# Forgetting heads: one block of scores per step, output products by quarters of banks, first keys transposed in the last query units

**Trace summary.** The page is one execution under the profiler, slowest core; times in us unless marked ns, Lnnn a source line. Parts: engine busy times, 40 slices in busy tenths (PEclk is TensorE's granted clock), DMA queues, the critical chain, the costliest instruction groups (busy, mean ns, idle before and its releaser), DMA issues.

```text
span 706.8 us, 9332 instructions; the slowest of 8 cores (691.7 to 706.8 us)
## 1 busy us (share of the span) xinstructions
PE 653.5 (92%) x3376; PEld 539.7 (76%) x3376; DVE 405.8 (57%) x774; ACT 310.6 (44%) x584; POOL 215.8 (31%) x223
## 2 busy tenths in 40 slices
PE   3699999999999997999999999999987998989895
PEld 1487676777887787978888888788885877878784
DVE  0774772644899975752410344943565778777423
ACT  2444852323532434542311343533455667668610
POOL 0000110123221243422321454663546414144400
PEclk9679999999999999999999999999996999999798
DMA  8989852553322235652341765544356142431501
GB/s 244 258 290 313 315 127 82 168 173 101 110 82 83 104 109 174 184 164 75 94 129 45 190 194 135 166 127 133 102 214 236 61 182 85 153 121 61 179 1 59
DMA packets 34305, 102.89 MB, mean 146 GB/s; under 512 B 4595, under 2 KB 6003, under 8 KB 30804
## 3 DMA queue, kind: packets, MB, share of 16 engines
q1 hardware_dynamic: 28468, 83.92, 38.3%
q0 software_dynamic: 5792, 18.39, 7.6%
HBM read 83.25 MB, written 19.04 MB: 145 GB/s over the span
## 4 chain that ended last, share of the span: by engine, by line
PE 65%; DVE 14%; DMA 9%; ACT 5%; issue 4%; POOL 2%; SPq 1%; ACTq 0%; DVEq 0%
PE ps L761 23%; PE ps L736 12%; PE ps L773 8%; PE ps L1906 4%; DVE conv L1364 3%; PE ps L1886 3%; PE ps L1956 3%; DMA ada_land<-in_w_ada 3%; PE ps L1921 3%; DVE conv L1360 2%; PE ps L716 2%; DMA land<-in_w_tiles 2%; PE ps L842 2%; DVE probs L2010 1%; DMA land<-in_w_groups 1%
## 5 line engine op out<-in xcount | busy, mean ns | idle before, releaser
L773 PE MATMUL ps<-h_second,ring 128*128 128x256 f32 (+2 forms) x528 | 81.0, 312 | 1.5 <-POOL ring L425 1.5
L773 PEld LDWEIGHTS ps<-h_second,ring 128*128 128x128 f32 x528 | 72.6, 188 | 8.4 <-issue 1.9
L761 PE MATMUL ps<-ring,h_second 128*128 128x512 f32 x288 | 71.7, 398 | 0.0
L2010 DVE TENSOR_TENSOR probs<-ps,probs 128x512 fp32r<-128x512 f32 x64 | 44.2, 690 | 46.4 <-ACT probs L2117 46.0
L761 PE MATMUL ps<-ring,h_first 128*128 128x512 f32 x288 | 70.1, 396 | 0.7 <-POOL ring L425 0.7
L761 PEld LDWEIGHTS ps<-ring,h_first 128*128 128x128 f32 x288 | 54.0, 188 | 14.2 <-POOL ring L425 1.1
L761 PEld LDWEIGHTS ps<-ring,h_second 128*128 128x128 f32 x288 | 53.1, 188 | 11.7
L2117 ACT ACTIVATE probs<-ps 128x512 fp32r<-128x512 f32 x64 | 37.9, 594 | 44.8 <-PE ps L1886 44.7
L584 POOL DMA_DIRECT2D scratch_v_m<-stag x14 | 11.4, 813 | 142.4 <-ACT stag L1000 142.4
L1000 ACT ACTIVATE stag<-ps 128x512 f32<-128x512 f32 x30 | 17.8, 597 | 83.3 <-PE ps L761 50.8
L736 PE MATMUL ps<-ring,h_first 128*128 128x512 f32 x192 | 53.2, 437 | 1.2 <-DVE h_first L1318 1.1
(11 more groups left out here) (260 smaller groups left out, 1332.7 us busy)
## 6 DMA issues: line engine op xcount, KB each, us to landing
land<-in_w_tiles SPq DMA_DIRECT2D x48, 256.0 KB, 3.4
xb<-in_xT SPq DMA_DIRECT2D x16, 512.0 KB, 8.7
ada_land<-in_w_ada SPq DMA_DIRECT2D x8, 1024.0 KB, 17.0
land<-in_w_groups SPq DMA_DIRECT2D x32, 256.0 KB, 3.7
pair<-scratch_g SPq DMA_DIRECT2D x8, 1024.0 KB, 4.9
x_rows<-in_x_rows SPq DMA_DIRECT2D x3, 2048.0 KB, 15.7
xb<-in_w_ada_gate SPq DMA_DIRECT2D x8, 512.0 KB, 4.9
scratch_k_f<-stag POOLq DMA_DIRECT2D x16, 256.0 KB, 2.8
```

What stands on the lines that cost most here:

```text
L761: ins = pe.matmul(bank, tokens(x, k, tok), piece[:, w, :], start=(k == 0 and x == 0 and w == 0), stop=(k == KT - 1 and x == 1))
L773: ins = pe.matmul(out, piece[:, w, k % 4 * P:(k % 4 + 1) * P], tokens(x, k, tok), start=(k == 0 and w == 0 and x == 0), stop=(k == KT - 1 ...
L2010: dve.tensor_sub(out_lo, ps[:, T_BANK + n % 2, :], hi.bitcast(F32)).then_inc(t_low, 1)
```

**Starting point.**

| what | value |
|---|---|
| time, three runs | 703.85, 720.0, 750.81 us; median 720.0 |
| profiled execution | 708.55 us, span of its slowest core 706.8 us |
| spans of the eight cores | 691.7 to 706.8 us, mean granted clock 0.959 to 0.980 |
| TensorE (PE) busy | 653.5 us, 92% |
| VectorE (DVE) busy | 405.8 us, 57% |
| ScalarE (ACT) busy | 310.6 us, 44% |
| chain that ended last | PE 65%, DVE 14%, DMA 9%, ACT 5%, issue 4% |
| PE on the output product (L1956) | x96, 26.4 us |
| DVE low half of the probabilities (L2010) | x64, 44.2 us busy, 46.4 us idle before it |

**Task.**

```python
fq = rms_norm(f_q.reshape(B, S, F_HEADS, F_DH), fox_qnorm_g[l])     # 8 forgetting heads x 64
fk = rms_norm(f_k.reshape(B, S, F_HEADS, F_DH), fox_knorm_g[l])
logf = log_sigmoid(f_f + b_fgate_f[l]);  F = cumsum(logf)
logits = einsum(q, k) / sqrt(d) + F[query] - F[key]                 # causal
y_f = (softmax(logits) @ v) * SiLU(f_z)
y_m = head_layer_norm(sigmoid(m_o) * mlstm(mq, mk, mv)) * SiLU(m_z) # 4 memory heads x 128
x = x + gate * (concat(y_m, y_f) @ w_out)                           # 1024 x 1024
```

**Change tried.** A score block leads its use by ten blocks (LEAD), so one block stands in every step and head u+2's first blocks begin before head u ends. The keys of pair 0 are transposed at the end of stage one, beside the query units QF+2 and QF+3, and two groups of pair 1 before the first step. The product with the values of a head's last step moves behind the next head's first transposes. The output product is cut in 32 quarters (contraction tile k, bank j) of three matmuls each: 21 are put beside steps from the seventh head's step 6 on, four beside the last head's closing chain, seven behind it; it starts in score banks as these come free. Exponentials, the split of the values and of the output weights take other steps, the first query split is allowed earlier, and the result is stored in four parts instead of two. What is computed is the same.

The core of the diff:

```diff
@@ -895,6 +901,19 @@
                 ins = pe.transpose(ps[:, SMALL_BANK, OWN + r * P:OWN + (r + 1) * P], hidden[:, r, :], ident)
             ins.then_inc(yt_psum, 1)
+        def first_keys(g):
+            if g == 0:
+                pe.wait_ge(kt_landed, 16)
+                pe.wait_ge(kw_ready, MEM_STEPS)
+            elif g == 1:
+                pe.wait_ge(c_sum, M_HEADS)
+            else:
+                pe.wait_ge(t_low, g - 1)
+            for j in range(4):
+                ins = pe.transpose(ps[:, T_BANK + g % 2, j * P:(j + 1) * P], kt_in[:, 4 * g + j, :], ident)
+            ins.then_inc(t_psum, 1)
         def memory_slot(s):
             if 1 <= s <= MEM_STEPS:
                 state(s - 1)
...
@@ -922,6 +941,8 @@
                 query_means(n - QF - 1)
             if n >= SLOT_0:
                 memory_slot(n - SLOT_0)
+            for g in FIRST_KEYS_AT.get(n, ()):
+                first_keys(g)
         query_means(PAIRS - 1)
         memory_slot(len(UNITS) - SLOT_0)
...
@@ -1146,6 +1167,13 @@
             act.activation(m_rstd[:, :], moments[:, :, 1], ACT.Ln, bias=eps[:, 0:1]).then_inc(m_log, 1)
             act.wait_ge(m_log, m + 1)
             act.activation(m_rstd[:, :], m_rstd[:, :], ACT.Exp, scale=-0.5).then_inc(m_root, 1)
+        def first_keys_high(g):
+            act.wait_ge(t_psum, g + 1)
+            if g == 0:
+                act.wait_ge(state_step, MEM_STEPS)
+                act.wait_ge(prep_done, M_HEADS)
+            act.activation(kf_first[0][:, g * NB:(g + 1) * NB], ps[:, T_BANK + g % 2, :], ACT.Copy).then_inc(t_high, 1)
         def memory_slot(s):
             halved = head_at(s, STATE_READ)
...
@@ -1584,6 +1614,11 @@
             dve.wait_ge(yt_psum, m + 1)
             dve.scalar_tensor_tensor(out=own[:, m, :], in0=ps[:, SMALL_BANK, OWN:], scalar=cols[:, C_MNORM + m:C_MNORM + m + 1],
                                      in1=own[:, ZM0 - QM0 + m, :], op0=ALU.mult, op1=ALU.mult).then_inc(ym_ready, 1)
+        def first_keys_low(g):
+            hi, lo = (part[:, g * NB:(g + 1) * NB] for part in kf_first)
+            dve.wait_ge(t_high, g + 1)
+            dve.tensor_sub(lo, ps[:, T_BANK + g % 2, :], hi.bitcast(F32)).then_inc(t_low, 1)
         def memory_slot(s):
             halved = head_at(s, STATE_READ)
...
@@ -1704,26 +1743,35 @@
     out_stored = [sem(f"out_stored{i}") for i in range(OT)]
     T_BANK, O_BANK, SMALL_BANK = 3, 5, 7
-    OUT_BANK = [0, 1, 2, 5]
+    OUT_BANK = [1, 2, 0, 5]
     STEPS = TT // 2
     S_BLOCKS = [(r, c) for r in range(OT) for c in range(TB)]
     PER_HEAD = len(S_BLOCKS)
     MAXED = PER_HEAD + OT
-    BESIDE = [(0, 1), (2,), (3,), (4,), (5,), (6,), (7,), ()]
-    EXPONENTIALS_AT = {3: (0, 0), 4: (0, 1), STEPS - 1: (1, 0)}
+    LEAD = PER_HEAD + 2
+    EXPONENTIALS_AT = {2: (0, 0), 4: (0, 1), 6: (1, 0)}
+    QUARTERS_AT = {(F_HEADS - 2, 6): 2, (F_HEADS - 2, 7): 2, **{(F_HEADS - 1, i): 3 if i == 5 else 2 for i in range(STEPS)}}
+    EARLY = [(0, 0), (0, 1), (0, 2), (1, 0), (1, 1), (1, 2), (2, 0), (2, 1), (0, 3), (1, 3), (2, 2), (2, 3)
+             ] + [(k, j) for k in range(3, KT - 2) for j in range(4)] + [(KT - 2, 0)]
+    LATE = [(KT - 1, 0), (KT - 2, 1), (KT - 1, 1), (KT - 2, 2), (KT - 1, 2), (KT - 2, 3), (KT - 1, 3)]
     def width_of(r, c):
         return NB if c < TB - 1 else PRE + (r + 1) * P - c * NB
-    USES = [("keys", 0, g) for g in range(4)]
+    AHEAD = 2
+    USES = [("keys", 0, g) for g in range(4)] + [("keys", 1, g) for g in range(AHEAD)]
     for _u in range(F_HEADS):
         for _i in range(STEPS):
             USES.append(("probs", _u, _i))
-            if _u % 2 == 0 and _u // 2 + 1 < PAIRS and _i % 2 == 1:
+            if _u % 2 == 0 and _u // 2 + 1 < PAIRS and _i % 2 == 1 and (_u or _i // 2 >= AHEAD):
                 USES.append(("keys", _u // 2 + 1, _i // 2))
     def use(kind, i, part):
...
@@ -1783,11 +1831,13 @@
             sp.wait_ge(one["stored"][s], stored_of(3 * TT))
         load_values(0)
         sp.dma_start(mask[:, :], a["masks"][:, MASK_QK, :]).then_inc(mask_landed, 16)
+        load_keys(1)
         for name in ("vector", "gpsimd"):
             sp.wait_ge(one["w_low_by"][name], sum(low_engine(w) == name for w in range(len(LOADS))))
         sp.dma_start(gate, scratch["gate"]).then_inc(gate_landed, 16)
         for n in range(1, PAIRS):
-            load_keys(n)
+            if n > 1:
+                load_keys(n)
             load_values(n)
             load_bias(2 * n)
             load_bias(2 * n + 1)
...
@@ -1797,11 +1847,12 @@
                 sp.wait_ge(s_used, MAXED * F_HEADS)
                 sp.dma_start(x_own[:, :, :], a["x_own"].rearrange("r p d -> p r d")).then_inc(x_landed, 16)
+        for j in range(4):
+            r, cut = j // 2, slice(j % 2 * NB, (j % 2 + 1) * NB)
+            sp.wait_ge(result_ready, j + 1)
+            sp.dma_start(out[r][:, cut], result[:, r, cut]).then_inc(out_stored[r], 16)
         for r in range(OT):
-            sp.wait_ge(result_ready, 2 * (r + 1))
-            sp.dma_start(out[r], result[:, r, :]).then_inc(out_stored[r], 16)
-        for r in range(OT):
-            sp.wait_ge(out_stored[r], 16)
+            sp.wait_ge(out_stored[r], 2 * 16)
     @block.gpsimd
     def _(pool):
...
@@ -1840,17 +1891,17 @@
             pool.tensor_tensor(out=wo[k][1][:, :], in0=late[:, k % 2, :], in1=wo[k][0][:, :].bitcast(F32), op=ALU.subtract
                                ).then_inc(wo_ready, 1)
+        pool.wait_ge(one["unit_done"], QF + 3)
+        split_query(0)
         units_over(pool)
-        split_query(0)
         pool.wait_ge(mask_landed, 2 * 16)
         diagonal(0)
+        memory_over(pool)
+        for i in range(2):
+            pool.memset(logits[i][:, 0, PRE + P:], 0.0).then_inc(padded, 1)
         split_query(1)
         pair_values_low(0)
         diagonal(1)
-        memory_over(pool)
-        for i in range(2):
-            pool.memset(logits[i][:, 0, PRE + P:], 0.0).then_inc(padded, 1)
         for n in range(1, PAIRS):
             split_query(2 * n)
             pair_values_low(n)
...
@@ -1941,51 +1987,61 @@
                 ins = pe.transpose(ps[:, SMALL_BANK, OWN + r * P:OWN + (r + 1) * P], yf_tok[:, r, :], ident)
             ins.then_inc(yf_psum, 1)
-        def output(k):
+        def output(k, j):
+            r, b = divmod(j, 2)
             pe.wait_ge(wo_ready, k + 1)
             if k < M_HEADS:
                 pe.wait_ge(ym_done, 1)
             else:
-                pe.wait_ge(y_done, k - M_HEADS + 1)
-            if k == 0:
-                pe.wait_ge(s_used, MAXED * F_HEADS)
+                pe.wait_ge(y_high, k - M_HEADS + 1)
+            if k == 0 and j < 3:
+                pe.wait_ge(s_used, used_after(PER_HEAD * F_HEADS - 3 + j))
+            elif k == 0:
                 pe.wait_ge(o_copied, F_HEADS - 1)
-            for r in range(OT):
-                for b in range(2):
-                    for j, (y, w) in enumerate(((y_hi, wo[k][0]), (y_hi, wo[k][1]), (y_lo, wo[k][0]))):
-                        ins = pe.matmul(ps[:, OUT_BANK[2 * r + b], :], y[:, k, r * P:(r + 1) * P], w[:, b * NB:(b + 1) * NB],
-                                        start=(k == 0 and j == 0), stop=(k == KT - 1 and j == 2))
-                    if k == KT - 1:
-                        ins.then_inc(projected, 1)
-        for i in range(4):
-            transposed(i)
+            for part, (y, w) in enumerate(((y_hi, wo[k][0]), (y_hi, wo[k][1]), (y_lo, wo[k][0]))):
+                if k >= M_HEADS and part == 2:
+                    pe.wait_ge(y_done, k - M_HEADS + 1)
+                ins = pe.matmul(ps[:, OUT_BANK[j], :], y[:, k, r * P:(r + 1) * P], w[:, b * NB:(b + 1) * NB],
+                                start=(k == 0 and part == 0), stop=(k == KT - 1 and part == 2))
+            if k == KT - 1:
+                ins.then_inc(projected, 1)
         for i in range(PER_HEAD):
             scores(0, i)
-        tail = 0
+        for i in range(AHEAD):
+            transposed(use("keys", 1, i))
+        for i in range(PER_HEAD, LEAD):
+            scores(1, i - PER_HEAD)
+        early = 0
         for u in range(F_HEADS):
             for i in range(STEPS):
                 n = use("probs", u, i)
                 transposed(n)
                 if n + 1 < len(USES) and USES[n + 1][0] == "keys":
                     transposed(n + 1)
-                if u + 1 < F_HEADS:
-                    for block_at in BESIDE[i]:
-                        scores(u + 1, block_at)
-                if u == F_HEADS - 1 and i >= 2:
-                    output(tail)
-                    tail += 1
+                if LEAD + STEPS * u + i < PER_HEAD * F_HEADS:
+                    scores(*divmod(LEAD + STEPS * u + i, PER_HEAD))
+                for _ in range(QUARTERS_AT.get((u, i), 0)):
+                    output(*EARLY[early])
+                    early += 1
                 if i:
                     weighted_values(u, i - 1)
+                elif u:
```

(107 more changed lines are left out.)

**Predicted.** TensorE was taken to bound the undisturbed steps at 1.61 us each. Savings of 3.5, 2, 10 and 2.5 us sum to 18 us, from some 707 to 689; the prediction was 690 us, range 678 to 706.

**Outcome.** The changed kernel took 680.38 us (median of 10 runs, 676.95 to 741.65), the kernel before 718.38 us (median of 10 runs, 698.86 to 750.81). In the profiled executions the slowest core's span fell from 706.8 to 678.4 us, and the mean of the eight spans from 696.9 to 672.6 us.

What follows compares the result with a forecast made beforehand.

Steps and rivals of the forecast that it cites:

- The view of the bound: Heads from about 529 us on: TensorE bounds undisturbed steps at 1.61 us; 58 steps average 2.12 us, 29.3 us over.
- even steps and quarters win half of some 20 us of waits, 10 us: Head changes, wait for output weights, last head's first steps: evened steps and output-product quarters save 10 of 20 us.
- a clock of 0.52: Start of the last head, 660 to 670 us: TensorE at 0.52 of its clock, read as a sign of waits.
- first keys earlier, 3.5 us: Start of stage two: scores begin 5.5 us earlier, less 2 us for transposes in stage one, saving 3.5 us.
- 2 us from the gap before the first step: Before the first step, near 545.41 us: the 2.38 us gap is filled with scores and keys, saving 2 us.
- The term at the end: From TensorE's stop at 698.2 us to 706.8: quarters and half-size stores cut 3.5 us, 1 lost again, saving 2.5.
- The way to end on the other side: Heads: VectorE and ScalarE hold the old pace while stage-one transposes stall query units; time stays at 708 us or slightly above.

**Why the prediction was right, and where it missed.**

The forecast was 690 us, 18 us less than before, faster by over 2% as the likeliest. The kernel took 680.38 us, a ratio of 0.9689 (interval 0.9642 to 0.9736), and the mean of the cores' spans fell by 24.3 us. The direction and the range held. The size did not come out of the sum as it stood: one term brought nearly twice its amount and one brought nothing, and that the two partly made up for each other is luck. The forecast also started from 707 us, the slowest core of one execution, where the ratio puts the kernel before near 702 us.

The main cause is that TensorE no longer waits in the heads. From head 1's first step to head 7's it was idle for 10.1 us before and for 0.4 us after (mean of the cores), and that stretch took 98.8 us before and 86.3 us after. With only the score blocks and the exponentials put back to their old steps TensorE was idle for 8.9 us there, the stretch took 98.2 us again, and the whole kernel had a ratio of 0.9856 to the kernel before instead of 0.9689. Three runs put these back one after another. With the exponentials alone in their old steps the stretch took 92.0 us, 5.7 more; with blocks nine steps ahead instead of ten as well, 94.0 us; with two blocks in a head's first step and none in its last as well, 98.2 us. What links them is one wait, at the end of a head: the next head's first transposes need the third exponential, which needs the maximum over the head's last score block. When that exponential stood in the step directly ahead, TensorE started 0.10 us after it ended; a step earlier, TensorE did not wait. Of the 5.7 us, 4.1 lie in that last step. The 4.2 us of the even blocks come from the same wait: a head's last step took 2.60 us with a block in it and 2.61 us without, so the second block in the first step, 0.70 us in each of six heads, was added on top.

- The view of the bound was right: TensorE at 1.61 us a step where undisturbed, against 2.12 us on average from the first step to the output product. The changed kernel makes its odd heads in 13.2 to 13.3 us, for eight steps, of which six take 1.61 us.
- The term "even steps and quarters win half of some 20 us of waits, 10 us" was mis-sized. From head 0's first step to the last product of the output the gain was 18.6 us: 12.5 in heads 1 to 6 and 6.8 in head 7, less 0.7 that head 0 lost. Taking half was a guess at how much VectorE and ScalarE would allow; they had room, as the steps of 1.61 us show. The gain also holds what the next three points say.
- The quarters of the output product, put beside steps without scores, are the second cause. With the product whole the kernel had a ratio of 0.9788 and took 8.2 us more in the traces, and TensorE waited 0.99, 0.95 and 0.30 us in steps that held neither scores nor output.
- The forecast had read a clock of 0.52 over the 10 us at the start of the last head as a sign of such waits in general. That row was the slowest core's, and the other seven showed 1.00 there. It cost that core some 4 us: its last head took 38.1 us, against 34.0 to 34.1 us on the five cores that kept 1.00 in it. Still, in the changed kernel no core has the low clock in its last head, and with the output product whole seven of the eight have, for 3.4 us on the mean of the cores.
- The move of a head's last product with the values behind the next head's first transposes was not in the sum by itself. Undone alone it cost 5.0 us by the traces and 4.1 us by the mean span of the cores (676.1 against 672.0 us).
- The term "first keys earlier, 3.5 us" failed. Scores did begin earlier, 3.2 us behind the last query product instead of 8.5, and the transposes cost only 0.9 us in stage one instead of 2. But with the first keys put back alone the kernel was no slower (ratio 0.9634). The step that failed was to take an earlier start for an earlier end: head 0 was held by ScalarE's wait for the load of the second pair's values, 5.0 us on one core and 4.0 us on the mean, and on four cores by the low clock behind it. That load landed 19.5 us behind the last query product with the early keys and 20.2 us without. With ScalarE's split of these values moved from steps 1 and 3 of head 0 to its steps 5 and 7, head 0 took 14.4 us instead of 18.5, and the mean span fell from 672.0 to 669.6 us.
- The term "2 us from the gap before the first step" can't be judged apart. From the last query product to head 1 the changed kernel was 4.7 us shorter, and 4.8 us shorter without the early keys too, so something else at the start gave that. Half of it or more is a term that the forecast did not have, the clock: in this stretch it stood at its lower level for 8.5 us before, on the mean of the cores and on each of them for at least 3.4, and for 0.9 us with the keys put back. The difference is worth an estimated 2.5 us (by the cores of the kernel before, which took 34.1 us for this stretch with 3.4 us of low clock and 37.5 with 13.7) to 3.8 us (at half the speed). Which move kept it up, the earlier split of the first query or the blocks and keys put into the gap, was not run.
- The term at the end, 8.6 us cut by 3.5 less 1 lost in the chain, rests on a row misread. At 698.2 us VectorE begins its first multiply with the gate; TensorE's last product starts at 700.9 us on that core, 5.9 us ahead of the end. The end, from the last product's start, fell from 6.5 to 4.4 us on the mean of the cores, 2.2 us for the 2.5 forecast; that the size fits is partly luck.
- The way to end on the other side, VectorE and ScalarE holding the steps at their old pace, did not come; what did come in its small form was the transposes' cost in stage one, 0.9 us in the query units.

The losses of the four undone parts (blocks and exponentials, the last product with the values, the quarters, the first keys) in the traces are 13.1, 5.0, 8.2 and -0.2 us, together 26.1 us for a difference of 26.2. That they sum so well is partly chance: in heads 1 to 6 they make 15.8 us for a gain of 12.5, at the start 1.4 for 4.7. Each run gives what its part is worth beside the others, not a share.

**What to carry to other kernels.**

When several in-order engines pass each step's work on, look at how long the steps are one by one, not at the average: the steps that are long show where two operations were crowded and where one filled too little. Place a long operation (here an exponential of 1.15 us in steps of 1.61) one step ahead of the step before its use, and leave no step of the bounding engine without other work to cover the copies of the step.

An earlier start is worth only what the next fixed time lets through. Before counting it, look for an operation in the first steps that waits for a load, and ask what releases the load.

The page shows the slowest core. Before a row of it becomes a term, look at the same stretch on the other cores: here the low clock at the last head was one core's, and the low clock at the start of the heads was on all eight.

**What the runs showed that I had not expected.**

A wait of one in-order engine for one load cost more than itself in pace: after TensorE's 3.74 us of idle time on core 1 the granted clock was 0.64 and 0.68 in two windows of 5 us, and four products took 1.22 us instead of 0.64, so they ran near the lower of the two levels (1.2 of 2.4 GHz) for a while. Without the wait the clock was 1.00 in the same windows. On the eight cores ScalarE's wait for that load was 3.3 to 5.0 us, and the clock fell on four of them.

The odd heads repeat to two hundredths: from the third step on, every step of the fourth head takes 1.60 to 1.62 us on all eight cores, while the cores reach that head up to 11 us apart.
